# A two-layer decoder trunk: the order of the products behind a norm, the pieces held back ahead of it, and the form of the first up chunk

**Profile.** How to read it: one execution, slowest core, us unless ns; L and a number is a source line. 1 busy time by engine, 2 the same in 40 slices (tenths; PEclk the granted TensorE clock), 3 DMA queues, 4 the chain that set the end, 5 groups by cost and what they waited for, 6 DMA issues and landing times.

```text
span 2119.5 us, 39305 instructions
## 1 busy us (share of the span) xinstructions
PE 2100.9 (99%) x14372; PEld 1927.3 (91%) x14372; DVE 1401.9 (66%) x2505; ACT 1158.7 (55%) x2116; POOL 2.7 (0%) x12
## 2 busy tenths in 40 slices
PE   9999999999999999999999999999999999999997
PEld 8999899999999998888887788899999999988886
DVE  5667677777676675455766558677776676755556
ACT  5655556555565554445556666466555555644442
POOL 0000000000000000000000000000000000000000
PEclk9999999999999999999999999999999999999999
DMA  9654647665655655555555454646665556466552
GB/s 348 235 167 161 224 154 235 198 202 184 208 183 197 198 182 180 193 200 189 171 184 166 162 179 167 210 159 200 201 212 187 191 184 208 163 237 218 192 188 97
DMA packets 201760, 408.77 MB, mean 193 GB/s; under 512 B 7632, under 2 KB 9168, under 8 KB 200656
## 3 DMA queue, kind: packets, MB, share of 16 engines
q1 hardware_dynamic: 201680, 407.71, 56.8%
HBM read 404.53 MB, written 3.15 MB: 192 GB/s over the span
## 4 chain that ended last, share of the span: by engine, by line
PE 97%; DVE 2%; ACT 1%; issue 0%; DMA 0%; DVEq 0%; ACTq 0%
PE acc L1412 31%; PE acc L1414 31%; PE acc L1413 31%; PE acc L1522 0%; PE acc L1696 0%; PE acc L1528 0%; PE acc L1670 0%; DVE w_lo L827 0%; PE acc L1594 0%; PE acc L1576 0%; PE acc L1740 0%; DVE x_tok L1381 0%; DVE x_tok L1385 0%; PE acc L1709 0%; DMA head_first<-in_first 0%
## 5 line engine op out<-in xcount | busy, mean ns | idle before, releaser
L827 DVE TENSOR_TENSOR w_lo<-raw,w_hi 128x512 fp32r<-128x512 f32 (+1 forms) x1446 | 956.0, 686 | 568.9 <-ACT w_hi L475 567.7
L475 ACT ACTIVATE w_hi<-raw 128x512 fp32r<-128x512 f32 (+1 forms) x1446 | 880.8, 629 | 695.6 <-PE acc L1414 693.0
L1412 PE MATMUL acc<-ffn_xT,w_hi 128*128 128x256 f32 x3016 | 835.4, 277 | 0.0
L1413 PE MATMUL acc<-ffn_xT,w_hi 128*128 128x256 f32 x3016 | 832.9, 276 | 0.0
L1414 PE MATMUL acc<-ffn_xT,w_lo 128*128 128x256 f32 x3016 | 832.9, 276 | 0.0
L1413 PEld LDWEIGHTS acc<-ffn_xT,w_hi 128*128 128x128 f32 x3016 | 566.5, 188 | 0.2
L1412 PEld LDWEIGHTS acc<-ffn_xT,w_hi 128*128 128x128 f32 x3016 | 566.2, 188 | 0.2
L1414 PEld LDWEIGHTS acc<-ffn_xT,w_lo 128*128 128x128 f32 x3016 | 566.2, 188 | 0.0
L1413 PE MATMUL acc<-w_lo,ffn_act 128*128 128x512 f32 (+1 forms) x699 | 271.3, 388 | 0.0
L1414 PE MATMUL acc<-w_hi,ffn_act 128*128 128x512 f32 (+1 forms) x699 | 271.3, 388 | 0.0
L1412 PE MATMUL acc<-w_hi,ffn_act 128*128 128x512 f32 (+1 forms) x699 | 271.3, 388 | 0.0
(11 more groups left out here) (255 smaller groups left out, 1203.7 us busy)
## 6 DMA issues: line engine op xcount, KB each, us to landing
raw<-in_ffn_w_up SPq DMA_DIRECT2D x176, 1024.0 KB, 5.1
raw<-in_ffn_w_down SPq DMA_DIRECT2D x88, 1024.0 KB, 5.1
raw<-in_diff_w_in SPq DMA_DIRECT2D x40, 1024.0 KB, 5.2
raw<-in_w_out SPq DMA_DIRECT2D x32, 1024.0 KB, 5.1
raw<-in_pool_w_in SPq DMA_DIRECT2D x16, 1024.0 KB, 5.3
raw<-in_mem_w_kv SPq DMA_DIRECT2D x12, 1024.0 KB, 11.1
head_first<-in_first SPq DMA_DIRECT2D x2, 1536.0 KB, 13.6
gb<-in_ln_g SPq DMA_DIRECT2D x12, 256.0 KB, 5.2
```

The source lines that it names most:

```text
L475: nc.scalar.activation(hi, raw_place(st, c, k, j), ACT.Copy).then_inc(hi_made, 1)
L827: nc.vector.tensor_tensor(lo, raw_place(st, c, k, j), hi.bitcast(F32), ALU.subtract).then_inc(lo_made, 1)
L1412: pe.matmul(out, w[0], x[0], start=start, stop=False, skip_group_check=True)
L1413: pe.matmul(out, w[0], x[1], start=False, stop=False, skip_group_check=True)
```

**Timings so far.**

| what | value |
|---|---|
| median of 3 runs | 2121.02 us (2120.91 to 2122.08) |
| the profiled execution's own time | 2121.23 us |
| its span in the trace | 2119.5 us |
| TensorE busy (PE) | 2100.9 us, 99% of the span |
| VectorE busy (DVE) | 1401.9 us, 66% |
| ScalarE busy (ACT) | 1158.7 us, 55% |
| share of PE in the chain that ended last | 97% |
| granted TensorE clock | 0.998 of full speed |
| the groups of 28 `blanks` in the chain (L1528) | at 291.78, 1018.98 and 1379.85 us, 3.13 us each |

**Computes.**

```python
for i in range(DEPTH):                                  # DEPTH = 2
    ...                                                 # mixer (pooling, or differential attention) and memory attention
    y = jnp.concatenate([mix, mem_o], axis=-1) @ w_out[i]
    x = _layernorm(DEEPNORM_ALPHA * x + y, ln1_g[i], ln1_b[i])
    f = _conv_ffn(x, ffn_w_up[i], ffn_conv_w[i], ffn_conv_b[i], ffn_w_down[i])
    x = _layernorm(DEEPNORM_ALPHA * x + f, ln2_g[i], ln2_b[i])

def _conv_ffn(x, w_up, conv_w, conv_b, w_down):
    S = x.shape[1]
    h = x @ w_up                                        # 2048 -> 11264
    hp = jnp.pad(h, ((0, 0), (CONV_WIDTH - 1, 0), (0, 0)))
    hc = conv_b + sum(conv_w[kk] * hp[:, kk:kk + S] for kk in range(CONV_WIDTH))
    gate = hc[..., :D_FF]
    up = hc[..., D_FF:]
    return (jax.nn.silu(gate) * up) @ w_down            # 5632 -> 2048
```

**Modification.** Four things are changed, at all three norms that another projection follows.

1. Behind a norm, TensorE takes the first eight granules of the first chunk for tile 0, then the same eight for tile 1, and the other eight for both tiles (`normed_chunk`). The eight granules of weights are split ahead into buffers of their own (`next_hi`, `next_lo`). Eight transposes of tile 0 stand between the last products of tile 1 in the chunk ahead of the norm. The blanks are gone.
2. The last chunk ahead of each norm holds three pieces back (before: two), the last of them split into a buffer of its own.
3. Gain, bias and split of the first eight feature tiles go by token tile, shared between ScalarE and VectorE in another way.
4. The first chunk of both up projections is a tokens chunk in 512 columns. ScalarE copies its result out, and eight transposes of TensorE bring it back into the form that the convolution reads.

```diff
-        def last_tokens_chunk(st, src, pieces=None, ready=None, held=1):
-            c, first = 3, st.pieces - held
+        def last_tokens_chunk(st, src, pieces=None, ready=None, norm=None):
+            c, first = 3, st.pieces - HELD
...
-            for k, j in granules[:-3]:
+            for i, (k, j) in enumerate(granules[:-3]):
+                if norm and i in (7, 8):
+                    pe.wait_ge(z_made[norm[0]][norm[1]], i - 6)
+                    transpose_kts(0, HEAD_BANK[0][i - 7], PIECE * (i - 7), PIECE).then_inc(banked[f"ln{norm[1] + 1}_{norm[0]}"], 1)
                 last_product(1, k, j).then_inc(granule_used, 1)
...
+        def transpose_kts(t, b, kt0, kts):
+            for f in range(kts):
+                ins = pe.transpose(acc[:, b, f * P:(f + 1) * P], x_tok[:, t, (kt0 + f) * P:(kt0 + f + 1) * P], ident[:, :])
             return ins
...
+        def normed_chunk(st, l, n):
+            stage, z, x = f"ln{n + 1}_{l}", z_made[l][n], normed_x[n]
+            def product(i, t):
+                hi, lo = split_place(st, 0, i // PIECE, i % PIECE)
+                ts = slice(t * P, (t + 1) * P)
+                pe.wait_ge(lo_made, st.granule(0, 0, i) + 1)
+                return product3(acc[:, t, :], (x[:, i, 0, ts], x[:, i, 1, ts]), (hi, lo), i == 0, i == KT - 1)
+            for i in range(HEAD):
+                if i == HEAD - 1:
+                    pe.wait_ge(z, 4)
+                    transpose_kts(1, HEAD_BANK[1][0], 0, 2).then_inc(banked[stage], 1)
+                    transpose_kts(1, DOUBLE_BANK, 0, 2).then_inc(banked[stage], 1)
+                    pe.wait_ge(z, 5)
+                    transpose_kts(1, PAIR_BANK, 2, 2).then_inc(banked[stage], 1)
+                if i % PIECE == 0:
+                    pe.wait_ge(split[stage], i // PIECE + 1)
+                product(i, 0)
+            for i in range(HEAD):
+                if i == 2:
+                    pe.wait_ge(z, 6)
+                    transpose_kts(1, HEAD_BANK[1][1], PIECE, PIECE).then_inc(banked[stage], 1)
+                if i in (4, 6):
+                    pe.wait_ge(z, 7)
+                    transpose_bank(stage, i // 2 + 2, i // 2 + 2, x_tok, i + 4)
+                if i in (0, 1, 2, 4):
+                    pe.wait_ge(split[stage], (3, 4, 5, 5, 6)[i])
+                product(i, 1).then_inc(granule_used, 1)
+            for i in range(HEAD, KT):
+                if i in (8, 10):
+                    transpose_bank(stage, i // 2 + 2, i // 2 + 2, x_tok, i + 4)
+                if i % 2 == 0:
+                    pe.wait_ge(split[stage], i // 2 + 3)
+                product(i, 0)
+                product(i, 1).then_inc(granule_used, 1)
```

VectorE's order around the norm (`norm_chunk`), and what ScalarE does beside it (`first_chunk`):

```diff
-            for j in range(PIECE):
-                lo_granule(nxt, 0, 0, j)
+            for i in range(HEAD):
+                lo_granule(nxt, 0, i // PIECE, i % PIECE)
             resid_tokens0(n_ln)
             norm_rsqrt(0)
-            z(0, 0, 2 * P)
-            z(0, 2 * P, 4 * P)
+            z(0, 0, CHUNK)
+            z(0, CHUNK, 2 * CHUNK)
+            z(0, 2 * CHUNK, D)
+            dve.wait_ge(banked[stage], 2)
+            for f in range(PIECE):
+                ins = scaled_to(1, f, HEAD_BANK[0][1], PIECE + f)
+            ins.then_inc(quad_scaled, 1)
+            lo_of(0, 0, 0, PIECE, 1)
+            lo_of(1, 0, PIECE, PIECE, 2)
             resid_tokens1(st, 0, n_ln)
             resid_tokens1(st, 1, n_ln)
             norm_rsqrt(1)
             z(1, 0, 2 * P)
-            z(1, 2 * P, 4 * P)
-            head(0).then_inc(head_made, 1)
-            head(1).then_inc(split[stage], 1)
-            z(0, CHUNK, 2 * CHUNK)
-            lo(1)
+            z(1, 2 * P, CHUNK)
+            dve.wait_ge(banked[stage], 4)
+            lo_single(0)
+            lo_single(1)
             z(1, CHUNK, 2 * CHUNK)
-            z(0, 2 * CHUNK, D)
+            lo_of(2, 1, 2, 2, 4, skip=2)
             z(1, 2 * CHUNK, D)
-            lo(2)
-            for i in range(PIECE, KT):
+            lo_of(3, 1, PIECE, PIECE, 5)
+            for i in range(HEAD, KT):
                 lo_granule(nxt, 0, i // PIECE, i % PIECE)
-                if i % 2 == 1 and i < KT - 2:
-                    lo((i + 1) // 2)
+                if i % 2 == 0:
+                    lo(i // 2)
```

```diff
             act_e.wait_ge(banked[stage], 1)
-            affine(0, 0, x[:, 0, 0, :]).then_inc(head_hi, 1)
-            affine(0, 1, x[:, 1, 0, :]).then_inc(hi_split[stage], 1)
-            split_bank(1)
-            split_bank(2)
-            for i in range(PIECE, KT):
+            affine_of(0, HEAD_BANK[0][0], 0, PIECE)
+            act_e.wait_ge(scaled[stage], 1)
+            hi_of(0, 0, 0, PIECE)
+            act_e.wait_ge(quad_scaled, n_ln + 1)
+            hi_of(1, 0, PIECE, PIECE)
+            for i in range(HEAD, HEAD + 5):
                 hi_granule(st, 0, i // PIECE, i % PIECE)
-                if i % 2 == 1 and i < KT - 2:
-                    split_bank((i + 1) // 2)
+            act_e.wait_ge(banked[stage], 3)
+            affine(x[:, 0, 0, P:2 * P], HEAD_BANK[1][0], slice(0, P), 0).then_inc(pair_hi, 1)
+            affine(x[:, 1, 0, P:2 * P], HEAD_BANK[1][0], slice(P, 2 * P), 1).then_inc(hi_split[stage], 1)
+            act_e.wait_ge(banked[stage], 5)
+            affine_of(2, PAIR_BANK, 2, 2, skip=2)
+            act_e.wait_ge(scaled[stage], 2)
+            hi_of(2, 1, 2, 2, skip=2)
+            act_e.wait_ge(banked[stage], 6)
+            affine_of(3, HEAD_BANK[1][1], PIECE, PIECE)
+            act_e.wait_ge(scaled[stage], 3)
+            hi_of(3, 1, PIECE, PIECE)
+            for b in range(4, KT // 2):
+                split_bank(b)
+                if b < 7:
+                    hi_granule(st, 0, 3, b - 3)
```

`affine_of` is one ScalarE instruction of 128 columns for each feature tile, `hi_of` one of up to 512 columns, `scaled_to` one VectorE instruction of 128 columns, `lo_of` one of up to 512 columns. The first up chunk comes back through a copy by ScalarE and eight transposes by TensorE:

```diff
             def ffn_up(g):
                 hi_piece(s_up[l], 2 * g + 1, 0)
+                if isinstance(g, int):
+                    act_e.wait_ge(granule_used, s_up[l].used(0))
+                    nc.scalar.activation(turned[:, :, :], acc[:, 0:2, :], ACT.Copy).then_inc(up_copied, 1)
...
+            normed_chunk(up, l, 0)
             for k in range(4):
                 for j in range(PIECE):
-                    normed_ahead(l, 0, PIECE * k + j)
-                    if k == j == 0:
-                        features_head(up, 2 * l)
-                        continue
-                    features_granule(up, 0, k, j, xT, 0)
-            features_chunk(up, 1, xT, 2)
+                    if (k, j) == (0, 2):
+                        pe.wait_ge(up_copied, l + 1)
+                        for f in range(4):
+                            for t in range(TT):
+                                ins = pe.transpose(acc[:, f // 2, (f % 2) * S + t * P:(f % 2) * S + (t + 1) * P],
+                                                   turned[:, t, f * P:(f + 1) * P], ident[:, :])
+                        ins.then_inc(up_turned, 1)
+                    features_granule(up, 1, k, j, xT, 2)
```

More of the change, by code:

```diff
@@ L53 @@
 LAST_BANK = (6, 7, 3)
-HEAD_BANK = 2
-GAP_BLANKS = 14
+HEAD = 2 * PIECE
+HELD = 3
+HEAD_BANK = ((2, 4), (5, 2))
+DOUBLE_BANK, PAIR_BANK = 3, 6
 OUT_PARTS = ((0, slice(0, 1024)), (0, slice(1024, D))) + tuple((1, slice(q * CHUNK, (q + 1) * CHUNK)) for q in range(4))
@@ L214, in build @@
     pair_split = [(f"w_{x}", [P, 2, CHUNK], F32R) for x in ("hi", "lo")]
-    _, _, _, _, up_hi2, up_lo2, _, up_hi, up_lo = region("up_head", [
-        split_x, margin, ("act", [P, FF_T - 2 * PIECE - 5, 2, S], F32R), apart] + [("pair_" + n, shape, dt) for n, shape, dt in pair_split] + [
-        ("rest", [P, 2 * S - APART], F32)] + held_split)
+    _, _, _, _, up_hi2, up_lo2 = region("up_pair", [split_x, margin, ("act", [P, FF_T - 2 * PIECE - 5, 2, S], F32R), apart] + pair_split)
     _, _, _, _, _, _, _, kv_hi2, kv_lo2 = region("kv_head", [
@@ L220, in build @@
         ("memT", [P, KT, 2, S], F32R), ("apart", [P, POOL_APART], F32)] + pair_split)
-    _, _, diff_hi, diff_lo = region("diff_head", [split_x, margin] + held_split)
+    head_split = [(f"w_{x}", [P, HEAD, CHUNK], F32R) for x in ("hi", "lo")]
+    _, _, next_hi, next_lo, held_hi, held_lo, turned = region("next", [split_x, margin] + head_split + [
+        ("held_" + n, shape, dt) for n, shape, dt in held_split] + [("tokens", [P, TT, CHUNK], F32)])
     out_gb, _, last_hi, last_lo = region("last", [("gb", [P, 2, D], F32), margin] + held_split)
@@ L258, in apart_at, with is_held @@
         return st in split_apart and isinstance(c, int) and (c, k, j // 2) == split_apart[st][2]
+    def is_held(st, c, k):
+        return st in s_out + s_down and isinstance(c, int) and (c, k) == (3, st.pieces - 1)
     def from_first(st, c):
@@ L270, in split_place @@
     def split_place(st, c, k, j):
-        if st in split_head and isinstance(c, int) and (c, k) == (0, 0):
-            hi, lo = split_head[st]
+        if st in normed_streams and isinstance(c, int) and c == 0 and k < HEAD // PIECE:
+            return next_hi[:, PIECE * k + j, :], next_lo[:, PIECE * k + j, :]
+        if is_held(st, c, k):
```

(127 more changed lines are left out.)

33 lines of the change are left out of this document (9 added, 24 removed).

**Predicted.** TensorE was taken to bound the kernel nearly everywhere except at three norms. Losses of 4.1 us less 1.8 us of stalls gave 2.3 us per norm, 7 us in all: 2114.0 us, between 2110.0 and 2118.5.

**Effect.** New time over old: 0.9983, so close to no change.

| | before | after |
|---|---|---|
| median | 2121.10 us (20 runs, 2120.15 to 2122.38) | 2117.70 us (20 runs, 2116.51 to 2119.18) |
| profiled execution: its time, its span | 2121.23, 2119.5 us | 2117.76, 2116.0 us |
| PE busy | 2100.9 us | 2092.2 us |
| granted clock | 0.998 | 0.998 |

The ratio is 0.9983, with a 95% interval of 0.9976 to 0.9990. The change takes off 3.4 us, 0.16% of the time. That lies in the stated range and is just under half of the 7 us that were forecast.

What follows compares the result with a forecast made beforehand.

Steps and rivals of the forecast that it cites:

- The loss per norm before: At each of three norms, blanks and waits beyond useful work lose about 4.1 us, 12.3 us in all, the most recoverable.
- Tile 1's chain is nearly hidden behind seven half granules: After each norm, 4.8 us of tile 0 products nearly cover tile 1's norming; start some 1 us later, stall few tenths.
- The feared case: Tile 0's splits also late, TensorE waiting before and after its eight granules: 5.5 us lost per norm, 2125.2 us in all.
- A wait for the second four feature tiles of tile 1: Four ScalarE instructions, then hi and lo, after tile 1's transposes: some 3 us against 1.8 us of TensorE work.
- The third held piece gives tile 0's split its time and costs nothing.: Ahead of each norm, the additional held piece gives time for tile 0's split, at no cost.
- The stalls: Tile 1's late chain start and the wait for its second four feature tiles: 1.8 us per norm together.
- The up chunk in 512 columns saves as much as its transposes cost.: First up chunk: a few hundredths saved per granule, 0.9 us of transposes per layer paid, so it cancels.
- The sum: Over three norms: 4.1 us lost before less 1.8 us of stalls gives 2.3 us per norm, 7 us in all.
- The likeliest case that was stated: Whole kernel faster by over 0.2%, given chance 0.74; within 0.2% had 0.20, slower by over 0.2% had 0.06.

**Why the prediction was right on the mechanism and twice too large on the gain.**

The kernel became faster by 3.4 us (2121.1 to 2117.7 us). **The main cause:** TensorE now has seven half granules of tile 0 (three products each) to do, 4.8 us, while VectorE norms tile 1, where it ran 3.3 us of blank matmuls and waited some 0.7 us before. With this order alone undone the kernel took 2136.0 us, and TensorE stood idle for 4.66 us at each norm (part of that price is the clock that fell with the gap). Laid side by side, the two traces differ by 1.48, 1.74 and 1.41 us at the three norms and by nothing in the other stretches behind the start, so the mechanism gives 4.6 us. It could give no more because two waits and a set of transposes took part of it back, point by point below. The traces close the account (us at each norm; a wait is the distance of two starts of TensorE less the usual distance):

| | norm 1 | norm 2 | norm 3 |
|---|---|---|---|
| before: blanks and the two waits behind them | 4.00 | 3.88 | 3.92 |
| after: the wait for tile 0's normed columns | 0.62 | 0.89 | 0.62 |
| after: the wait at the fifth granule of tile 1 | 1.31 | 1.31 | 1.31 |
| so less blanks and waits by | 2.07 | 1.68 | 1.99 |
| gained in the stretch | 1.48 | 1.74 | 1.41 |

- **The loss per norm before, 4.1 us, and 12.3 us as the most that can come back.** It held as a measure of time in which nothing useful was made, a little high over three norms (11.8 us by the first row above). It did not say that the blanks earn their place: with them left out of the kernel before, it took 2125.3 us instead of 2121.0, since TensorE's granted clock fell to 0.51 behind a gap of 3.10 us. The prediction priced no clock. It did no harm to the sum, since after the change no wait at a norm is longer than 1.3 us and the clock is granted in full there (1.00 over the microseconds behind each of these waits). It did harm to the price of the order undone, forecast at some 12 us and measured at 18.3.
- **Tile 1's chain is nearly hidden behind seven half granules; it starts some 1 us later than before, with a stall of a few tenths.** Right on the chain and its delay, but the stall did not come. VectorE takes tile 1's first residual half 0.03 us after TensorE has gone on behind tile 1's last product (293.69 against 293.66); before the change it was 0.88 us ahead of that point. That is the forecast delay of some 1 us. But tile 1's transposes start 0.24 us behind the last product ahead of them, against 0.23 without a wait: the chain, 4.32 us to its first normed columns, just fits behind 4.8 us of work. The feared case that tile 0's splits come late as well did not come either: TensorE starts tile 0's granules 0.12 us behind tile 1's last product, without a wait.
- **A wait for the second four feature tiles of tile 1, 1.2 us.** Right: 1.31 us at each of the three norms. With one scaling instruction instead of four, which gives three of the four feature tiles another tile's gain, it fell to 0.57 us and the kernel took 2115.9 us.
- **"The third held piece gives tile 0's split its time and costs nothing."** This step failed: the wait for tile 0's normed columns was put at nothing. The stalls were put at 1.8 us per norm, and measured 1.9, 2.2 and 1.9 us, since this wait came and the stall ahead of tile 1's transposes did not. The change does not only bring tile 0's sum forward by 2.7 us, it also puts eight instead of four splits of 0.60 us ahead of it on VectorE. VectorE reached the sum 1.0 us later than it could have (285.0 us, where 284.0 was possible), and TensorE stood at tile 0's transposes for 0.62, 0.89 and 0.62 us. With four of these splits cut to 16 columns (TensorE then reads `hi` in place of `lo` there) the wait was gone but for 0.25 us at the second norm, and the kernel took 2115.8 us. No run took the third held piece back alone.
- **The up chunk in 512 columns saves as much as its transposes cost.** This step failed too, and it is the term with the largest error. The eight transposes cost 0.8 us per layer: with seven of them left out both layers' stretches were 0.72 us shorter and the kernel took 2116.0 us. In the table, norms 1 and 3 gained 0.59 and 0.58 us less than their blanks and waits shrank, while norm 2, which has no such chunk, gained 0.06 more. So the form costs about 0.6 us net per layer, 1.2 us in all, and the 512 columns save about 0.2 us of the 0.8; that is an estimate from these differences, as no run kept the 256-column form.
- **The sum.** 12.3 - 5.4 = 6.9 us were forecast. The traces have 11.8 us of blanks and waits before, 6.1 us of waits after, and about 1.2 us for the up chunks: 4.5 us, against 4.6 us measured between the marks. Of the 2.3 us that are missing, about 1.2 are the up chunk, 0.7 the stalls and 0.5 the loss before. With the missed wait, three of the four scalings and most of the transposes taken away at once the kernel took 2111.5 us. That kernel leaves out parts of the computation and only prices these terms.
- **The remaining 1.1 us** between 4.6 us in the traces and 3.5 us between the spans stand at the start of the program, where the code is the same: the first mark is at 204.90 us instead of 203.79, behind a longer wait for the first load. With the code ahead of it unchanged, the same mark stood at 203.96, 205.06, 205.11, 204.52 and 203.80 us in the traces of five variants of the changed kernel, and at 207.02 us in that of the kernel before without blanks. So it scatters by more than this difference from one trace to another. Whether the changed kernel starts later on the average was not settled: the medians of 20 runs differ by 3.4 us, not by 4.6, which would speak for it, and one trace per kernel can't decide it.

The likeliest case that was stated, faster by over 0.2%, did not come about: 0.16% is just short of it.

**What to carry to other kernels.**

Filling a wait of the bounding engine with real work pays its length at most, minus what the new order puts in front of the engine that makes the wait: before moving work ahead, count what that other engine has queued at the moment when the moved result comes. After a wait is filled, look for the next one a few instructions later, here in a chain with four small ScalarE instructions of 1.51 us, where one large one took 0.78. Price a new form of a product by the work that brings its result back, and check it on a place that has not got it: here the norm without an up chunk. And price an idle gap of TensorE by what it does to its clock as well as by its length: matmuls that nobody reads can be worth their time.

**What the runs showed of the hardware.**

- A gap of 3.10 us without TensorE work was followed, at the first norm, by a granted clock of 0.51 over the next 2 us and 0.64 over the 2 us behind that; at the third norm the clock stood at 1.00 for the first 1.2 us behind such a gap and at 0.57 over the 4 us after. Around a gap of 4.66 us it was 0.50 from 296 to 302 us, where the gap ended at 297.53. Waits of 1.3 us at a norm left it at 1.00. The kernel with three gaps of the first kind took 4.3 us more than the one with blanks in them, and the kernel with three of the second 18.3 us more than the one with products in them, the idle time included.
- One ScalarE instruction of 512 columns that reads the accumulator and applies gain and bias took 0.78 us, four of 128 columns in a row 1.51 us.
- The start of one and the same code scattered: the first product of the output projection came between 203.8 and 207.0 us over eight traces. Part of it was the wait for the third part of the first load, from nothing that stood out to 2.0 us at TensorE.
- Losses at one norm that lie microseconds apart on a saturated engine added up within a tenth: 5.2 us singly, 5.7 us together.
